# Attention with keys on the partitions, maxima by transpose and product, denominators from ones in the values

## The chip, the cores and the metric

The kernel runs on eight cores of one Trainium2 chip. Each core computes 128 of the 1024 output rows and shares nothing with the others while it runs. The metric is the device time of the slowest core in microseconds (us).

## The reference, cut to what matters

One layer with three branches (latent attention, a short convolution, a recurrence) that are gated, merged and added to the input. The change is in the attention: 1280 keys (1024 tokens and 256 of the context), 8 heads, 64 values a head, float32.

```python
def softmax_attention(q, k, v):
    s = jnp.einsum('bqhd,bkhd->bhqk', q, k) * ATTN_SCALE
    p = jax.nn.softmax(s, axis=-1)
    return jnp.einsum('bhqk,bkhd->bqhd', p, v)
```

## The kernel before

A core runs phases one after the other, with a barrier of all engines between them: start, project, recurrence, settle, attention, gate_branches, merge_out. Each engine has its program written out by hand, in order, and waits on named semaphores.

Settle makes what attention reads: normalised latents (`kvn`, `qn`), the values of all heads (`keep.values`, ten tiles of 128 keys by 512, copied by ScalarE at L1440), and the gate products (L1360). GpSimd makes constants (L1448, L1449) and then a gain (L1453 to L1456).

Attention (L1511) handles one head at a time, OWN = 128 queries against NTOK = 1280 keys in NT = 10 tiles. On TensorE:

- `keys(p, k)` (L1561): the keys of a pair of heads into `k_ps`, one of the KKV = 2 depth slices per call, in pieces of 512, 512 and 256 keys. ScalarE copies each head's half to `keep.keys` (L1627).
- `queries(h)` (L1569): 128x128, three depth slices. VectorE multiplies it by the rotation into `q` (L1657).
- `scores(h)` (L1579): `q` is the weight and the keys move, so `s_ps` has queries on the partitions and 1280 keys in a row.
- `turn(h, n)` (L1587): transposes of the probabilities, ten per head in groups of 4, 4 and 2; ScalarE copies them out (L1637).
- `outputs(h)` (L1594): ten products, values (64 columns) as weights, turned probabilities moving.

VectorE takes the row maximum (L1662, L1663), ScalarE the exponential with its sum (L1631), VectorE the reciprocal of the sum and the scaling (L1667, L1668), and at the end the copy to `keep.mixed` (L1681). There is one `s_ps`: scores of the next head wait for the exponential of this one. Every float32 product stands in the trace as two MATMUL records and two LDWEIGHTS records, a transpose as one of each.

TensorE's order is the loop at L1605: scores of the next head, two turns, one slice of keys of a later pair (for h up to 4), the last turn, queries of head h + 2 (for h up to 5), outputs of this head. In the text a head "with keys" is such a pass of the loop with h = 0 to 4.

Of the kernel before, what the change touches and what calls it, by code (L numbers as in the profile page):

```python
# [1275 lines left out]
def settle(nc, sem, io, keep, stack):  # L1276
# [8 lines left out]
    gain, prod = map(four, ("gn_gain", "gn_prod"))  # L1285
# [32 lines left out]
    with nc.Block() as block:  # L1318
# [33 lines left out]
        def _(pe):  # L1352
# [44 lines left out]
            nc.tensor.matmul(flat(head_sum), head_ones, flat(gain[:]), start=True, stop=True).then_inc(bonus_mm, 1)  # L1397
# [16 lines left out]
        def _(act):  # L1414
# [23 lines left out]
            for t in range(NT):  # L1438
                act.wait_ge(v_mm, t + 1)
                nc.scalar.activation(keep.values[:, t, :], v_ps[t % 2], ACT.Copy).then_inc(v_done, 1)  # L1440
# [4 lines left out]
        def _(pool):  # L1445
            link = Link(pool_link, pool)
            nc.gpsimd.tensor_tensor(prod[:], rk[:, T_K:T_K + PAIRS, 0:OWN], keep.r[:, 0:PAIRS, :], ALU.mult).then_inc(prod_done, 1)
# [5 lines left out]
            link(nc.gpsimd.tensor_tensor(gain[:], gn_th[:, 0], gn_th[:, 1], ALU.add))  # L1453
            link(nc.gpsimd.tensor_tensor(gain[:], gain[:], across(slope[:]), ALU.mult))
            link(nc.gpsimd.tensor_tensor(gain[:], gain[:], across(offset[:]), ALU.add))
            nc.gpsimd.tensor_tensor(gain[:], gain[:], prod[:], ALU.mult).then_inc(gain_done, 1)  # L1456
# [54 lines left out]
def attention(nc, sem, io, keep, stack):  # L1511
# [4 lines left out]
    q = sb("q", [P, 2, OWN])  # L1516
    probs, turned = sb("probs", [P, 2, NTOK]), sb("probs_turned", [P, 2, NT, P])
    top, total = sb("top", [P, 2, 1]), sb("total", [P, 2, 1])
    s_ps, k_ps, small_ps = ps("s_ps", [P, 3 * 512]), ps("k_ps", [P, 3 * 512]), ps("turn_ps", [P, 2, 4, P])
    first_in = [sem(f"gb_first{b}") for b in range(2)]  # L1520
    names = ("q_mm", "q_done", "k_mm", "k_done", "s_mm", "top_done", "exp_done", "probs_done", "turn_mm", "turn_done", "o_mm", "o_done", "link")
    S = {n: sem(f"at_{n}") for n in names}
    TURNS = [(0, 4), (4, 8), (8, NT)]

    SMALL = [("queries", 0, 0), ("queries", 1, 0)]
    for h in range(HEADS):
        SMALL += [("turn", h, n) for n in range(len(TURNS))]
        SMALL += [("queries", h + 2, 0)] if h + 2 < HEADS else []
        SMALL += [("outputs", h, 0)]
    bank_of = lambda kind, h, n=0: small_ps[:, SMALL.index((kind, h, n)) % 2]  # L1530

    def freed(eng, kind, h, n=0):

        i = SMALL.index((kind, h, n)) - 2
        if i >= 0:
            kind, h, n = SMALL[i]
            if kind == "queries":
                eng.wait_ge(S["q_done"], h + 1)
            elif kind == "turn":
                eng.wait_ge(S["turn_done"], h * len(TURNS) + n + 1)  # L1540
            else:
                eng.wait_ge(S["o_done"], h + 1)

    rows_of = lambda e: slice(e * NOPE, (e + 1) * NOPE)
    with nc.Block() as block:
# [9 lines left out]
        def _(pe):  # L1555
            def keys(p, k):
# [6 lines left out]
                if k == KKV - 1:  # L1563
                    last.then_inc(S["k_mm"], 1)

            def queries(h):
                freed(pe, "queries", h)
                for k in range(KQ):
                    last = nc.tensor.matmul(bank_of("queries", h)[:, 0, :], uq[:, h, k * P:(k + 1) * P], keep.qn[:, k, :],  # L1569
                                            start=k == 0, stop=k == KQ - 1)  # L1570
                last.then_inc(S["q_mm"], 1)

            def scores(h):
                pe.wait_ge(S["q_done"], h + 1)
                pe.wait_ge(S["k_done"], h + 1)
                if h:
                    pe.wait_ge(S["exp_done"], h)
                for a, b in pieces_of(NTOK):
                    last = nc.tensor.matmul(s_ps[:, a:b], q[:, h % 2, :], keep.keys[:, h % 2, a:b], start=True, stop=True)  # L1579
                last.then_inc(S["s_mm"], 1)  # L1580

            def turn(h, n):
                a, b = TURNS[n]
                pe.wait_ge(S["probs_done"], h + 1)
                freed(pe, "turn", h, n)
                for t in range(a, b):
                    last = nc.tensor.transpose(bank_of("turn", h, n)[:, t - a, :], probs[:, h % 2, t * P:(t + 1) * P], keep.ident[:])  # L1587
                last.then_inc(S["turn_mm"], 1)

            def outputs(h):  # L1590
# [5 lines left out]
                last.then_inc(S["o_mm"], 1)  # L1596

            for k in range(KKV):
                keys(0, k)
# [3 lines left out]
            keys(1, 0)  # L1603

            for h in range(HEADS):  # L1605
                if h + 1 < HEADS:
                    scores(h + 1)
                turn(h, 0)
                turn(h, 1)

                p, k = (h + 1) // 2 + 1, 1 - h % 2
                if p < PAIRS:
                    keys(p, k)
                turn(h, 2)
                if h + 2 < HEADS:
                    queries(h + 2)
# [3 lines left out]
        def _(act):  # L1620
# [21 lines left out]
            for h in range(HEADS):  # L1642
                for n in range(len(TURNS)):
                    turn(h, n)
                if h + 1 < HEADS:
                    exponentials(h + 1)
                if h % 2 == 0 and h + 2 < HEADS:
                    keys(h + 2)
                    keys(h + 3)

        @block.vector
        def _(dve):
            link = Link(S["link"], dve)

            def queries(h):
                dve.wait_ge(S["q_mm"], h + 1)
                nc.vector.tensor_tensor(q[:, h % 2, :], bank_of("queries", h)[:, 0, :], keep.rope_q[:, h % 2, :],  # L1657
                                        ALU.mult).then_inc(S["q_done"], 1)
# [402 lines left out]
```

## Time and profile before

| | us |
|---|---|
| median of 3 runs | 826.2 (826.01 to 827.75) |
| the profiled execution | 832.85 |
| its span, slowest core (core 6) | 831.2 |
| spans of the eight cores | 814.4 to 831.2 |
| attention on core 6, first weight load to the last copy | 663.21 to 740.13 |

The profiled execution is itself 6.65 us above the median. Busy shares over the span are TensorE 87%, VectorE 50%, ScalarE 37% and GpSimd 13%. In the traces "PE" is TensorE's products and "PEld" its weight loads, "DVE" is VectorE, "ACT" ScalarE and "POOL" GpSimd. A product's record lasts until its data has left the array, so records in a row overlap: 128 columns are 273 ns long, but the next one starts about 110 ns after it. "PEclk" is the granted clock of TensorE: 1.00 is 2.4 GHz, 0.50 is 1.2 GHz, and a number between them is a stretch with some of each.

### The profile page before, as it was taken

The page shows a single profiled execution, that of the slowest core. Times are in us where ns is not written, and L with a number is a line of the kernel's source. Part 1 is how long each engine was busy: PE and PEld are TensorE (multiplying, and loading weights), DVE is VectorE, ACT ScalarE, POOL GpSimd, SP SyncE. Part 2 cuts the span into 40 slices and gives each one's busy share as a digit, 9 for nine tenths or more (in the row PEclk, how much of TensorE's full clock was granted, in tenths as well). Part 3 has the DMA queues.
Part 4 walks back from the last instruction along what each step waited for, and adds up shares of the span by engine and source line. Part 5 has one row for each costly group of instructions (what it writes and reads, how often), then busy time and mean ns, then how long its engine had stood idle before and what let it go on. Part 6 is the DMA issues. An engine that isn't in the chain of part 4 may idle for free. (4 is left out here: it accounts for less than half of the span.)

```text
span 831.2 us, 20009 instructions; the slowest of 8 cores (814.4 to 831.2 us)
## 1 busy us (share of the span) xinstructions
PE 727.3 (87%) x8580; PEld 545.9 (66%) x8580; DVE 419.0 (50%) x992; ACT 307.6 (37%) x668; POOL 106.0 (13%) x205
## 2 busy tenths in 40 slices
PE   5967999999999486898998987787989999979996
PEld 1234777788888326787887877676534367779842
DVE  1379448771101253889898987862380033332231
ACT  3454112210200054777767776632332144420101
POOL 8614211121210200000000001000304000000000
PEclk9978999999999797999999999999799999999999
DMA  8930110011031451000000021000669090019550
GB/s 262 341 114 24 51 50 26 26 34 44 25 108 57 133 153 51 2 4 5 3 4 3 4 83 51 4 2 3 229 195 328 28 344 12 1 44 301 216 225 25
DMA packets 16891, 75.14 MB, mean 90 GB/s; under 512 B 1826, under 2 KB 2082, under 8 KB 14500
## 3 DMA queue, kind: packets, MB, share of 16 engines
q1 hardware_dynamic: 16372, 71.90, 26.5%
q10 hardware_dynamic: 432, 1.97, 0.7%
q8 instruction: 68, 1.11, 0.6%
q14 instruction: 19, 0.16, 0.1%
HBM read 71.37 MB, written 2.49 MB: 89 GB/s over the span
## 5 line engine op out<-in xcount | busy, mean ns | idle before, releaser
L393 PE MATMUL in_ps<-h_hi,in_hi 128*128 128x512 f32 (+1 forms) x312 | 80.1, 366 | 8.9 <-ACT h_hi L523 8.9
L393 PE MATMUL in_ps<-h_lo,in_hi 128*128 128x512 f32 (+1 forms) x312 | 79.4, 363 | 3.4 <-POOL h_lo L482 1.7
L393 PE MATMUL in_ps<-h_hi,in_lo 128*128 128x512 f32 (+1 forms) x312 | 78.9, 362 | 0.0
L393 PEld LDWEIGHTS in_ps<-h_hi,in_hi 128*128 128x128 f32 x312 | 52.8, 190 | 19.3 <-ACT h_hi L523 10.2
L393 PEld LDWEIGHTS in_ps<-h_lo,in_hi 128*128 128x128 f32 x312 | 52.3, 190 | 15.2 <-DVE h_lo L426 3.5
L393 PEld LDWEIGHTS in_ps<-h_hi,in_lo 128*128 128x128 f32 x312 | 52.5, 190 | 9.8 <-POOL in_lo L476 0.5
L476 POOL TENSOR_TENSOR in_lo<-in_raw,in_hi 128x1024 fp32r<-128x1024 f32 x13 | 32.0, 2464 | 153.6 <-ACT in_hi L496 153.6
L496 ACT ACTIVATE in_hi<-in_raw 128x1024 fp32r<-128x1024 f32 x13 | 13.8, 1058 | 94.1 <-PE in_ps L393 90.0
L710 PE MATMUL w_ps<-xm,raw 64*64 64x64 f32 x1248 | 44.8, 222 | 3.9 <-DVE xm L1027 3.4
L710 PEld LDWEIGHTS w_ps<-xm,raw 64*64 64x64 f32 x1248 | 40.3, 137 | 6.5 <-DVE xm L1027 6.1
L1733 PE MATMUL gb_ps<-h_own,rk 128*128 128x128 f32 (+1 forms) x352 | 39.7, 275 | 1.1 <-PEq L1895 1.1
L1733 PEld LDWEIGHTS gb_ps<-h_own,rk 128*128 128x128 f32 x352 | 39.5, 192 | 1.3 <-issue 1.3
L972 DVE COPY_PREDICATED block<-m_block,raw 128x64 f32<-128x64 uint8 x104 | 23.8, 229 | 29.8 <-ACT raw L867 27.1
L677 PE MATMUL front_ps<-wda,up 128*64 128x128 f32 x416 | 29.0, 299 | 11.1 <-ACT wda L815 8.6
L224 PE MATMUL mod_ps<-wm,silu 128*2 128x512 f32 x64 | 30.3, 618 | 9.1 <-DMA wm<-wm_dram 9.1
L1259 POOL COPY v_st<-rk 128x512 f32<-128x512 f32 x13 | 8.0, 613 | 227.4 <-PE front_ps L693 227.2
L468 DVE RECIPROCAL kk_factor<-kk_factor 128x512 f32<-128x512 f32 (+1 forms) x12 | 33.8, 2820 | 5.8 <-ACT kk_factor L510 5.7
L700 PE MATMUL xt_ps<-xt,wp 64*64 64x64 f32 x832 | 29.9, 221 | 6.8 <-DVE wp L1017 6.7
L825 ACT ACTIVATE th<-front_ps,half_bias 128x128 f32<-128x128 f32 x104 | 29.5, 366 | 13.0 <-PE front_ps L677 13.0
L677 PEld LDWEIGHTS front_ps<-wda,up 128*64 128x64 f32 x416 | 25.6, 151 | 12.3 <-ACT wda L815 8.8
L1657 DVE TENSOR_TENSOR q<-turn_ps,rope_q 128x128 f32<-128x128 f32 x8 | 2.3, 292 | 61.0 <-PE turn_ps L1569 61.0
L700 PEld LDWEIGHTS xt_ps<-xt,wp 64*64 64x64 f32 x832 | 26.3, 134 | 9.1 <-DVE wp L1017 8.6
(285 smaller groups left out, 1407.8 us busy)
## 6 DMA issues: line engine op xcount, KB each, us to landing
rk<-w_in_dram SPq DMA_DIRECT2D x22, 512.0 KB, 6.3
wm<-wm_dram SPq DMA_DIRECT2D x8, 1024.0 KB, 19.4
in_raw<-w_in_dram SPq DMA_DIRECT2D x16, 512.0 KB, 3.8
rk<-w_merge_dram SPq DMA_DIRECT2D x3, 2048.0 KB, 11.6
gate_raw<-w_merge_dram SPq DMA_DIRECT2D x3, 2048.0 KB, 13.0
br_w<-w_merge_dram SPq DMA_DIRECT2D x6, 1024.0 KB, 14.1
x_in<-x_dram SPq DMA_DIRECT2D x10, 512.0 KB, 22.4
po_w<-w_out_dram SPq DMA_DIRECT2D x1, 4096.0 KB, 15.7
```

What stands on the lines that cost most here:

```text
L224: last = nc.tensor.matmul(mod_ps[0:2, a:e], keep.silu[:, k, :], wm[:, k % RAWS, a:e], start=k == 0, stop=k == KD - 1)
L393: last = nc.tensor.matmul(out_ps[:, b, a:e], w[:, b, k * P:(k + 1) * P], h[:, k, a:e], start=k == 0 and w is w_hi and h is hi, stop=k == K ...
L468: link(nc.vector.reciprocal(root, root))
L476: nc.gpsimd.tensor_tensor(w_lo[:, n % 2, :], raw[:, n % RAWS, :], w_hi[:, n % 2, :].bitcast(F32), ALU.subtract).then_inc(w_lo_done, 1)
L496: nc.scalar.activation(w_hi[:, n % 2, :], raw[:, n % RAWS, :], ACT.Copy).then_inc(w_hi_done, 1)
L677: last = nc.tensor.matmul(front_wide[feats(e), m, p, :], keep.up[:, m, at:at + HEAD], turned if e else wda[:, m, :], start=True, stop=True)
L700: last = nc.tensor.matmul(out[rows(x), h, :], lhs[rows(x), h, :], rhs[rows(x), h, :], start=True, stop=True)
L710: last = nc.tensor.matmul(w_ps[rows(x), h, :], raw[v % 2][rows(x), h // PAIRS, 0, h % PAIRS, :], xm[rows(x), h, :], start=True, stop=True)
L825: last = nc.scalar.activation(th[:, m, p, :], front_wide[:, m, p, :], ACT.Tanh, scale=0.5, bias=keep.half_bias[:, i:i + 1])
L972: nc.vector.copy_predicated(block[:].rearrange("p (e u) t -> p e u t", e=2), keep.m_block[:, :, at].rearrange("p (e u) t -> p e u t", e=2) ...
L1259: nc.gpsimd.tensor_copy(v_st[:], seg(rk, slice(T_V, T_V + PAIRS), v)).then_inc(v_done, 1)
L1733: last = nc.tensor.matmul(place(c, t), raw[n % RAWS][:, k * P:(k + 1) * P], h, start=k == 0, stop=k == KD - 1)
```

## The change

- `scores`: the keys of a tile are now the weight and `q` moves. `s_ps` holds keys on the partitions, ten tiles of 128 queries. The probabilities are then already in the layout that `outputs` reads, and the ten transposes per head and their copies are gone.
- The maximum. `key_maximum` takes, for each partition and query, the maximum over the ten tiles (reads with a stride of 128 elements, writes 128x128). `turn_peaks` transposes that, `maximum` reduces it to one value per query and multiplies the identity by it, `spread_top` multiplies the diagonal by a matrix of ones, which puts each query's maximum on all partitions. `lower` copies that out and subtracts it from the scores (128x1280) into `probs`; ScalarE takes the exponential in place.
- The denominator. `keep.values` gets 64 ones between the two heads of a pair, so `outputs` has 128 weight columns, 64 of values and 64 of ones: half of `o_ps` is the output, the other half the sum, and `normalise` divides at the end (reciprocal of 64x128 and a multiplication).
- `scores` of the next head wait for `lower`, no longer for the exponential. Two more constants are made by GpSimd in settle, and two of settle's buffers lie in an unused part of `rk`, since the values need more room.

```diff
-    gain, prod = map(four, ("gn_gain", "gn_prod"))
+    gain, prod = (rk[:, T_V + 2 + b, OWN + PAIRS * P:OWN + 2 * PAIRS * P].rearrange("p (u t) -> p u t", t=P) for b in range(2))
...
-                nc.scalar.activation(keep.values[:, t, :], v_ps[t % 2], ACT.Copy).then_inc(v_done, 1)
+                nc.scalar.activation(keep.values[:, t, :, 0:3:2, :], v_ps[t % 2].rearrange("p (a b c) -> p a b c", b=2, c=HEAD), ACT.Copy).then_inc(v_done, 1)
...
+            nc.gpsimd.memset(keep.values[:, :, :, 1, :], 1.0)
+            nc.gpsimd.memset(keep.all_ones[:], 1.0)
...
+    s_t = s_ps[:, 0:NTOK].rearrange("p (t q) -> p t q", q=P)
+    q_ps, high_ps = small_ps[:, 0, 0, :], small_ps[:, 0, 1, :]
+    peaks_ps, o_ps = small_ps[:, 1, 0, :], small_ps[:, 1, 1, :]
...
+    def values_and_ones(t, h):
+        return keep.values[:, t, h // 2, h % 2:h % 2 + 2, :]
...
             def queries(h):
-                freed(pe, "queries", h)
+                if h:
+                    pe.wait_ge(S["q_done"], h)
+                if h >= 2:
+                    pe.wait_ge(S["lower_done"], h - 1)
...
-                    pe.wait_ge(S["exp_done"], h)
-                for a, b in pieces_of(NTOK):
-                    last = nc.tensor.matmul(s_ps[:, a:b], q[:, h % 2, :], keep.keys[:, h % 2, a:b], start=True, stop=True)
+                    pe.wait_ge(S["lower_done"], h)
+                for t in range(NT):
+                    last = nc.tensor.matmul(s_t[:, t, :], keep.keys[:, h % 2, t * P:(t + 1) * P], q[:, h % 2, :], start=True, stop=True)
                 last.then_inc(S["s_mm"], 1)
-            def turn(h, n):
-                a, b = TURNS[n]
-                pe.wait_ge(S["probs_done"], h + 1)
-                freed(pe, "turn", h, n)
-                for t in range(a, b):
-                    last = nc.tensor.transpose(bank_of("turn", h, n)[:, t - a, :], probs[:, h % 2, t * P:(t + 1) * P], keep.ident[:])
-                last.then_inc(S["turn_mm"], 1)
+            def turn_peaks(h):
+                pe.wait_ge(S["peaks_done"], h + 1)
+                if h >= 2:
+                    pe.wait_ge(S["o_done"], h - 1)
+                nc.tensor.transpose(peaks_ps, peaks[:], keep.ident[:]).then_inc(S["peaks_mm"], 1)
+            def spread_top(h):
+                pe.wait_ge(S["diag_done"], h + 1)
+                pe.wait_ge(S["q_done"], min(h + 2, HEADS))
+                nc.tensor.matmul(high_ps, keep.all_ones[:], high[:], start=True, stop=True).then_inc(S["high_mm"], 1)
             def outputs(h):
-                freed(pe, "outputs", h)
-                pe.wait_ge(S["turn_done"], (h + 1) * len(TURNS))
+                pe.wait_ge(S["exp_done"], h + 1)
+                pe.wait_ge(S["top_done"], min(h + 2, HEADS))
+                if h:
+                    pe.wait_ge(S["o_done"], h)
                 for t in range(NT):
-                    last = nc.tensor.matmul(bank_of("outputs", h)[rows_of(h % 2), 0, :], keep.values[:, t, h * HEAD:(h + 1) * HEAD],
-                                            turned[:, h % 2, t, :], start=t == 0, stop=t == NT - 1)
+                    last = nc.tensor.matmul(o_ps, values_and_ones(t, h), probs[:, h % 2, t, :], start=t == 0, stop=t == NT - 1)
...
             for k in range(KKV):
-                keys(0, k)
+                keys(0, k, PIECES)
             queries(0)
             queries(1)
             scores(0)
-            keys(1, 0)
+            keys(1, 0, PIECES)
+            turn_peaks(0)
+            spread_top(0)
             for h in range(HEADS):
                 if h + 1 < HEADS:
                     scores(h + 1)
-                turn(h, 0)
-                turn(h, 1)
+                if h + 2 < HEADS:
+                    queries(h + 2)
                 p, k = (h + 1) // 2 + 1, 1 - h % 2
                 if p < PAIRS:
-                    keys(p, k)
-                turn(h, 2)
-                if h + 2 < HEADS:
-                    queries(h + 2)
+                    keys(p, k, PIECES[0:1])
+                if h + 1 < HEADS:
+                    turn_peaks(h + 1)
+                if p < PAIRS:
+                    keys(p, k, PIECES[1:])
+                if h + 1 < HEADS:
+                    spread_top(h + 1)
                 outputs(h)
...
-                act.wait_ge(S["top_done"], h + 1)
-                nc.scalar.activation(probs[:, h % 2, :], s_ps[:, 0:NTOK], ACT.Exp, scale=SCALE, bias=top[:, h % 2, :],
-                                     accum_out=total[:, h % 2, :]).then_inc(S["exp_done"], 1)
-            def turn(h, n):
-                a, b = TURNS[n]
-                act.wait_ge(S["turn_mm"], h * len(TURNS) + n + 1)
-                nc.scalar.activation(turned[:, h % 2, a:b, :], bank_of("turn", h, n)[:, 0:b - a, :], ACT.Copy).then_inc(S["turn_done"], 1)
+                act.wait_ge(S["lower_done"], h + 1)
+                nc.scalar.activation(probs[:, h % 2], probs[:, h % 2], ACT.Exp, scale=SCALE).then_inc(S["exp_done"], 1)
             keys(0)
             keys(1)
             exponentials(0)
             for h in range(HEADS):
-                for n in range(len(TURNS)):
-                    turn(h, n)
-                if h + 1 < HEADS:
-                    exponentials(h + 1)
                 if h % 2 == 0 and h + 2 < HEADS:
                     keys(h + 2)
                     keys(h + 3)
+                if h + 1 < HEADS:
+                    exponentials(h + 1)
...
+            def key_maximum(h):
+                dve.wait_ge(S["s_mm"], h + 1)
+                nc.vector.reduce_max(peaks[:], s_t.rearrange("p t q -> p q t"), AX.X).then_inc(S["peaks_done"], 1)
             def maximum(h):
-                dve.wait_ge(S["s_mm"], h + 1)
-                link(nc.vector.reduce_max(top[:, h % 2, :], s_ps[:, 0:NTOK], AX.X))
-                nc.vector.tensor_scalar(top[:, h % 2, :], top[:, h % 2, :], -SCALE, None, ALU.mult).then_inc(S["top_done"], 1)
+                dve.wait_ge(S["peaks_mm"], h + 1)
+                nc.vector.reduce_max(top[:], peaks_ps, AX.X).then_inc(S["top_done"], 1)
+                dve.wait_ge(S["top_done"], h + 1)
+                nc.vector.tensor_scalar(high[:], keep.ident[:], top[:], None, ALU.mult).then_inc(S["diag_done"], 1)
+            def lower(h):
+                dve.wait_ge(S["high_mm"], h + 1)
+                if h >= 2:
+                    dve.wait_ge(S["o_mm"], h - 1)
+                link(nc.vector.tensor_copy(level[:, 0, :], high_ps))
+                nc.vector.tensor_tensor(probs[:, h % 2], s_t, level[:].broadcast_to([P, NT, P]), ALU.subtract).then_inc(S["lower_done"], 1)
             def normalise(h):
-                dve.wait_ge(S["exp_done"], h + 1)
-                link(nc.vector.reciprocal(total[:, h % 2, :], total[:, h % 2, :]))
-                nc.vector.tensor_scalar(probs[:, h % 2, :], probs[:, h % 2, :], total[:, h % 2, :], None,
-                                        ALU.mult).then_inc(S["probs_done"], 1)
+                e = h % 2
+                dve.wait_ge(S["o_mm"], h + 1)
+                link(nc.vector.reciprocal(share[rows_of(e)], o_ps[rows_of(1 - e)]))
+                nc.vector.tensor_tensor(keep.mixed[rows_of(e), 0, h // 2, :], o_ps[rows_of(e)], share[rows_of(e)],
+                                        ALU.mult).then_inc(S["o_done"], 1)
             queries(0)
             queries(1)
+            key_maximum(0)
             maximum(0)
+            lower(0)
             for h in range(HEADS):
-                normalise(h)
+                if h + 1 < HEADS:
+                    key_maximum(h + 1)
+                if h + 2 < HEADS:
+                    queries(h + 2)
                 if h + 1 < HEADS:
                     maximum(h + 1)
-                if h + 2 < HEADS:
-                    queries(h + 2)
-                dve.wait_ge(S["o_mm"], h + 1)
-                nc.vector.tensor_copy(keep.mixed[rows_of(h % 2), 0, h // 2, :],
-                                      bank_of("outputs", h)[rows_of(h % 2), 0, :]).then_inc(S["o_done"], 1)
+                    lower(h + 1)
+                normalise(h)
...
-            keep.keys, keep.values = sb("keys", [P, 2, NTOK]), sb("values", [P, NT, W])
+            keep.keys, keep.values = sb("keys", [P, 2, NTOK]), sb("values", [P, NT, PAIRS, 3, HEAD])
+            keep.all_ones = sb("all_ones", [P, P])
```

On TensorE, in the pass of the loop for h = 0, before (`ident` is the identity; a name behind the arrow first moves, the second is the weight):

```order
L1579 MATMUL s_ps<-keys,q 128x512 x2
L1579 MATMUL s_ps<-keys,q 128x256
L1587 MATMUL turn_ps<-ident,probs 128x128 x8
L1561 MATMUL k_ps<-kvn,uk 128x512 x2
L1561 MATMUL k_ps<-kvn,uk 128x256
L1587 MATMUL turn_ps<-ident,probs 128x128 x2
L1569 MATMUL turn_ps<-qn,uq 128x128 x3
L1594 MATMUL turn_ps<-probs_turned,values 64x128 x10
```

and the same pass after:

```order
L1573 MATMUL s_ps<-q,keys 128x128 x10
L1563 MATMUL turn_ps<-qn,uq 128x128 x3
L1552 MATMUL k_ps<-kvn,uk 128x512
L1580 MATMUL turn_ps<-ident,peaks 128x128
L1552 MATMUL k_ps<-kvn,uk 128x512
L1552 MATMUL k_ps<-kvn,uk 128x256
L1585 MATMUL turn_ps<-high,all_ones 128x128
L1593 MATMUL turn_ps<-probs,values 128x128 x10
```

Ten transposes became one, queries moved ahead of the keys, and the keys are split around the one transpose.

On VectorE, the first rows of attention before:

```order
L1657 TENSOR_TENSOR q<-turn_ps,rope_q 128x128 x2
L1662 TENSOR_REDUCE top<-s_ps 128x1
L1663 TENSOR_SCALAR top<-top 128x1
L1667 RECIPROCAL total<-total 128x1
L1668 TENSOR_SCALAR probs<-probs,total 128x1280
```

and after:

```order
L1654 TENSOR_TENSOR q<-turn_ps,rope_q 128x128 x2
L1658 TENSOR_REDUCE peaks<-s_ps 128x128
L1662 TENSOR_REDUCE top<-turn_ps 128x1
L1664 TENSOR_SCALAR high<-ident,top 128x128
L1670 COPY level<-turn_ps 128x128
L1671 TENSOR_TENSOR probs<-s_ps,level 128x1280
```

Between scores and the next scores stand five operations of VectorE with a transpose and a product of TensorE between them, where two and one of ScalarE stood.

## Rows read from the trace of the kernel before

**Rows 1.** Span and mean granted clock of the slowest core.

```profile
core 6: 831.2 us, clock 0.961
```

**Rows 2.** Busy time by stretch, core 6: stretch and its length, busy time (instructions), PEclk.

```profile
683.44:692.03 8.59, 8.59 (x49) 6.18 (x48) 3.18 (x6) 3.96 (x6) 0.00 (x0) 1.00 0.34 136
717.79:725.01 7.22, 6.88 (x44) 5.10 (x43) 3.17 (x6) 3.95 (x6) 0.00 (x0) 1.00 0.01 2
...
732.00:735.70 3.70, 1.50 (x10) 1.05 (x10) 1.24 (x3) 1.47 (x3) 0.00 (x0) 1.00 0.00 0
735.70:739.90 4.20, 4.04 (x20) 3.82 (x20) 0.06 (x1) 0.00 (x0) 0.00 (x0) 0.59 0.00 0
```

**Rows 3.** Timeline of one head with keys: start, length, engine, what.

```profile
683.46 2.40 PE L1579 MATMUL s_ps<-keys,q 128*128 128x512 f32 x6
...
685.90 1.49 DVE L1662 TENSOR_REDUCE top<-s_ps 128x1 f32<-128x1280 f32 x1 [1.07 <-PE s_ps L1579]
...
688.83 0.75 PEld L1569 LDWEIGHTS turn_ps<-qn,uq 128*128 128x128 f32 x6
...
689.70 2.16 PEld L1594 LDWEIGHTS turn_ps<-probs_turned,values 128*64 128x64 f32 x20
...
692.03 0.30 PEld L1579 LDWEIGHTS s_ps<-keys,q 128*128 128x128 f32 x2 [0.17 <-issue]
```

**Rows 4.** Groups of instructions on VectorE: busy us, mean ns of one.

```profile
L1662 DVE TENSOR_REDUCE top<-s_ps 128x1 f32<-128x1280 f32 x8 | 11.9, 1492 | 9.6 <-PE s_ps L1579 9.6
L1668 DVE TENSOR_SCALAR probs<-probs,total 128x1280 f32<-128x1280 f32 x8 | 7.1, 887 | 0.3
L1867 DVE SCALAR_TENSOR_TENSOR mg_term<-kk,mg_br_ps 128x512 f32<-128x512 f32 x4 | 2.8, 688 | 10.1 <-PE mg_br_ps L1815 10.1
L1681 DVE COPY mixed<-turn_ps 64x128 f32<-64x128 f32 x8 | 2.3, 288 | 21.6 <-PE turn_ps L1594 21.6
```

**Rows 5.** Timeline, the start of attention.

```profile
671.41 2.31 PE L1561 MATMUL k_ps<-kvn,uk 128*128 128x512 f32 x6
...
673.33 1.33 ACT L1631 ACTIVATE probs<-s_ps,top 128x1280 f32<-128x1280 f32 x1 [3.03 <-DVE top L1663]
...
674.86 0.30 PEld L1579 LDWEIGHTS s_ps<-keys,q 128*128 128x128 f32 x2 [1.54 <-issue]
```

**Rows 6.** Timeline, the last head and the next phase.

```profile
729.62 2.37 PE L1594 MATMUL turn_ps<-probs_turned,values 128*64 128x128 f32 x20 [0.56 <-ACT probs_turned L1637]
...
733.35 1.09 PE L1587 MATMUL turn_ps<-ident,probs 128*128 128x128 f32 x8 [1.37 <-DVE probs L1668]
...
735.76 4.04 PE L1594 MATMUL turn_ps<-probs_turned,values 128*64 128x128 f32 x20 [0.57 <-ACT probs_turned L1637]
...
740.90 1.19 PEld L1733 LDWEIGHTS gb_ps<-h_own,rk 128*128 128x128 f32 x10 [1.35 <-issue]
```

**Rows 7.** Timeline of settle on core 6: two gate products, a reciprocal and the constants' slot.

```profile
587.42 1.26 POOL L1453 TENSOR_TENSOR gn_gain<-gn_th 128x512 f32<-128x512 f32 x1 [3.65 <-ACT gn_th L1422]
...
610.75 7.03 PE L1360 MATMUL settle_ps<-rk,h_own 128*128 128x512 f32 x16
...
616.06 0.95 DVE L1500 RECIPROCAL ql_root<-ql_root 128x128 f32<-128x128 f32 x1
...
620.72 10.07 PE L1360 MATMUL settle_ps<-gate_raw,h_own 128*128 128x512 f32 x16 [2.95 <-DMA gate_raw<-w_merge_dram]
```

**Rows 8.** Core 0, busy time by stretch: a wait in settle, its last head.

```profile
611.40:614.20 2.80, 0.01 (x2) 0.00 (x1) 2.12 (x4) 0.60 (x1) 0.00 (x0) 1.00 1.03 226
614.20:618.00 3.80, 3.80 (x9) 1.81 (x10) 0.00 (x0) 0.00 (x0) 0.00 (x0) 1.00 1.04 209
...
722.50:726.20 3.70, 1.53 (x11) 1.06 (x10) 1.24 (x3) 1.47 (x3) 0.00 (x0) 1.00 0.00 0
726.20:729.00 2.80, 2.37 (x20) 2.16 (x20) 0.29 (x1) 0.00 (x0) 0.00 (x0) 1.00 0.00 0
```

**Rows 9.** Timeline in the recurrence: four fills by GpSimd.

```profile
504.97 1.92 POOL L1264 MEMSET kk<- 128x512 f32 x4
```

More of the change, by code:

```diff
@@ L1396, in _ @@
             pe.wait_ge(gain_done, 1)
-            nc.tensor.matmul(flat(head_sum), head_ones, flat(gain[:]), start=True, stop=True).then_inc(bonus_mm, 1)
+            nc.tensor.matmul(flat(head_sum), head_ones, flat(gain), start=True, stop=True).then_inc(bonus_mm, 1)
             gates(2)
@@ L1452, in _ @@
             pool.wait_ge(prod_done, 1)
[L1453 to L1456, printed above, removed]
+            link(nc.gpsimd.tensor_tensor(gain, gn_th[:, 0], gn_th[:, 1], ALU.add))
+            link(nc.gpsimd.tensor_tensor(gain, gain, across(slope[:]), ALU.mult))
+            link(nc.gpsimd.tensor_tensor(gain, gain, across(offset[:]), ALU.add))
+            nc.gpsimd.tensor_tensor(gain, gain, prod, ALU.mult).then_inc(gain_done, 1)
             pool.wait_ge(kr_in, KR_LOADS * 16)
@@ L1515, in attention @@
     uq, uk = keep.uq, keep.uk
-    q = sb("q", [P, 2, OWN])
-    probs, turned = sb("probs", [P, 2, NTOK]), sb("probs_turned", [P, 2, NT, P])
-    top, total = sb("top", [P, 2, 1]), sb("total", [P, 2, 1])
+    q, probs = sb("q", [P, 2, OWN]), sb("probs", [P, 2, NT, P])
+    top, peaks, high = sb("top", [P, 1]), sb("peaks", [P, P]), sb("high", [P, P])
+    share, level = sb("share", [P, P]), sb("level", [P, 1, P])
     s_ps, k_ps, small_ps = ps("s_ps", [P, 3 * 512]), ps("k_ps", [P, 3 * 512]), ps("turn_ps", [P, 2, 4, P])
+    s_t = s_ps[:, 0:NTOK].rearrange("p (t q) -> p t q", q=P)
+    q_ps, high_ps = small_ps[:, 0, 0, :], small_ps[:, 0, 1, :]
+    peaks_ps, o_ps = small_ps[:, 1, 0, :], small_ps[:, 1, 1, :]
     first_in = [sem(f"gb_first{b}") for b in range(2)]
-    names = ("q_mm", "q_done", "k_mm", "k_done", "s_mm", "top_done", "exp_done", "probs_done", "turn_mm", "turn_done", "o_mm", "o_done", "link")
+    names = ("q_mm", "q_done", "k_mm", "k_done", "s_mm", "peaks_done", "peaks_mm", "top_done", "diag_done", "high_mm", "lower_done",
+             "exp_done", "o_mm", "o_done", "link")
     S = {n: sem(f"at_{n}") for n in names}
[L1523 to L1542, printed above, removed]
     rows_of = lambda e: slice(e * NOPE, (e + 1) * NOPE)
+    def values_and_ones(t, h):
+        return keep.values[:, t, h // 2, h % 2:h % 2 + 2, :]
     with nc.Block() as block:
@@ L1555, in _, with keys @@
         def _(pe):
-            def keys(p, k):
+            def keys(p, k, pieces):
                 if p and k == 0:
                     pe.wait_ge(S["k_done"], 2 * p)
-                for a, b in pieces_of(NTOK):
+                for a, b in pieces:
                     last = nc.tensor.matmul(k_ps[:, a:b], uk[:, p, k * P:(k + 1) * P], keep.kvn[:, k, a:b],
                                             start=k == 0, stop=k == KKV - 1)
-                if k == KKV - 1:
+                if k == KKV - 1 and b == NTOK:
                     last.then_inc(S["k_mm"], 1)
             def queries(h):
-                freed(pe, "queries", h)
+                if h:
+                    pe.wait_ge(S["q_done"], h)
+                if h >= 2:
+                    pe.wait_ge(S["lower_done"], h - 1)
                 for k in range(KQ):
-                    last = nc.tensor.matmul(bank_of("queries", h)[:, 0, :], uq[:, h, k * P:(k + 1) * P], keep.qn[:, k, :],
+                    last = nc.tensor.matmul(q_ps, uq[:, h, k * P:(k + 1) * P], keep.qn[:, k, :],
                                             start=k == 0, stop=k == KQ - 1)
@@ L1576, in scores @@
                 if h:
-                    pe.wait_ge(S["exp_done"], h)
-                for a, b in pieces_of(NTOK):
-                    last = nc.tensor.matmul(s_ps[:, a:b], q[:, h % 2, :], keep.keys[:, h % 2, a:b], start=True, stop=True)
+                    pe.wait_ge(S["lower_done"], h)
+                for t in range(NT):
+                    last = nc.tensor.matmul(s_t[:, t, :], keep.keys[:, h % 2, t * P:(t + 1) * P], q[:, h % 2, :], start=True, stop=True)
                 last.then_inc(S["s_mm"], 1)
-            def turn(h, n):
-                a, b = TURNS[n]
-                pe.wait_ge(S["probs_done"], h + 1)
-                freed(pe, "turn", h, n)
-                for t in range(a, b):
-                    last = nc.tensor.transpose(bank_of("turn", h, n)[:, t - a, :], probs[:, h % 2, t * P:(t + 1) * P], keep.ident[:])
-                last.then_inc(S["turn_mm"], 1)
+            def turn_peaks(h):
[7 more added lines that the diff above has]
+                nc.tensor.matmul(high_ps, keep.all_ones[:], high[:], start=True, stop=True).then_inc(S["high_mm"], 1)
             def outputs(h):
-                freed(pe, "outputs", h)
-                pe.wait_ge(S["turn_done"], (h + 1) * len(TURNS))
+                pe.wait_ge(S["exp_done"], h + 1)
+                pe.wait_ge(S["top_done"], min(h + 2, HEADS))
+                if h:
+                    pe.wait_ge(S["o_done"], h)
                 for t in range(NT):
-                    last = nc.tensor.matmul(bank_of("outputs", h)[rows_of(h % 2), 0, :], keep.values[:, t, h * HEAD:(h + 1) * HEAD],
-                                            turned[:, h % 2, t, :], start=t == 0, stop=t == NT - 1)
+                    last = nc.tensor.matmul(o_ps, values_and_ones(t, h), probs[:, h % 2, t, :], start=t == 0, stop=t == NT - 1)
                 last.then_inc(S["o_mm"], 1)
+            PIECES = pieces_of(NTOK)
             for k in range(KKV):
-                keys(0, k)
+                keys(0, k, PIECES)
             queries(0)
@@ L1665, in normalise @@
-            def normalise(h):
-                dve.wait_ge(S["exp_done"], h + 1)
-                link(nc.vector.reciprocal(total[:, h % 2, :], total[:, h % 2, :]))
-                nc.vector.tensor_scalar(probs[:, h % 2, :], probs[:, h % 2, :], total[:, h % 2, :], None,
-                                        ALU.mult).then_inc(S["probs_done"], 1)
+                if h >= 2:
+                    dve.wait_ge(S["s_mm"], h - 1)
+                nc.vector.tensor_tensor(q[:, h % 2, :], q_ps, keep.rope_q[:, h % 2, :], ALU.mult).then_inc(S["q_done"], 1)
```

5 lines of the change are left out of this document (2 added, 3 removed).

## The prediction

> **What bounds the kernel now.** I read the spans of the cores first, then busy time by stretch, then the timeline of one head, then the groups on VectorE. Core 6 is the slowest [rows 1], so its stages set the time. A head with keys takes 8.59 us and TensorE is busy for all of it. Without keys (h = 5) it is 7.22 us with 6.88 busy [rows 2]. So the attention is bound by TensorE, except in the last head, where it is busy for 1.50 of 3.70 us. VectorE (3.18 us of 8.59) and ScalarE (3.96) run beside it. Removing products from TensorE shortens the phase only if nothing else becomes the longest chain, and that is the question here.
>
> **What one product costs.** Weights of 128 columns: a load is 0.19 long (two in 0.30 are 0.11 apart), and six take 0.75, so (0.75 - 0.19) / 5 = 0.112 us from one record to the next. Weights of 64 columns: twenty in 2.16, some 0.107 apart [rows 3]. Six key records last 2.31 and the last of them runs on about 0.17 after the next could start, so a slice of keys is 2.14: 0.86 for the first piece and 1.28 for the other two [rows 5]. A reader starts 0.2 after the last record's successor could.
>
> **Part 1, scores and outputs.** Scores were six records in 2.40, less the 0.17: 2.2 us. They become 20 x 0.112 = 2.24, the same. Outputs go from 20 x 0.107 = 2.14 to 20 x 0.112 = 2.24, so +0.1. The Trainium skill ("TensorE: Matmul & The Clock Gate", section on LDWEIGHTS) says that a weight load's time goes by its number of columns, whatever the rows; by that alone twice the columns would double the loads of `outputs`. The rows here have the loads hidden beside the products at 128 columns, so I take 0.1. What goes is ten transposes a head.
>
> **Part 2, a head with keys after the change.** TensorE's stream is 2.24 scores + 0.67 queries + 0.86 keys + 0.11 transpose + 1.28 keys + 0.22 spread + 2.24 outputs = 7.62. Against it stands the chain, with the first score load at 0 and its stream from 0.11. Scores end at 2.35 and VectorE starts at 2.55. The trace has no strided maximum with 128 results. The nearest row is the maximum over the same 1280 elements, 1.49 [rows 4]; I take it. That gives 4.04, the load of the transpose at 4.09 and its stream at 4.20. TensorE got there at 3.88, so it stands for 0.32. Then keys to 5.59 and spread to 5.81. In their shadow lie the rest of the transpose, the small maximum (0.29, like the 0.288 copy [rows 4]) and the diagonal (0.2: 0.887 for 1280 columns, so mostly fixed cost [rows 4]), ready at about 5.0. The spread's data are there at 6.0, the copy is 0.29, the subtraction (PSUM and SBUF in) has its nearest row in 0.688 for 512 columns; from it to the maximum's 1.49 for 1280 the slope is that of one operation, so I take 1.49 [rows 4]: 7.83, next score load 7.88. TensorE ends outputs at 8.05, next load 7.94. **Both limits are within 0.1 us of each other.** I take 8.0. With the 0.17 pause ahead of scores [rows 3] it is 8.15, and if the wait at the transpose vanished, 7.7. The saving is 8.59 - 8.0 = 0.59 a head, 0.44 to 0.89, times five: **-2.95** (-2.2 to -4.4).
>
> **Part 3, a head without keys (h = 5).** Nothing lies between transpose and spread, so the chain is bare. Diagonal at 5.0, spread data at 5.5, copy and subtraction to 7.36, next scores at 7.45 to 7.6, against 7.22 [rows 2]: **+0.3**.
>
> **Part 4, the last two heads.** Same chain for scores(7), `lower` ends at 7.36, the exponential (1.33 [rows 5]) at 8.7. But `outputs(7)` also waits for `normalise(6)`, whose reciprocal is 0.95 [rows 7] where a copy stood: outputs(6) are read at 7.8, + 0.95 + 0.29 = 9.06. So outputs(7) load at 9.1, are readable at 11.6, and with reciprocal and product the phase ends at 12.9. Before: from the scores load at 725.01 to outputs(7) at 735.76 + 2.40 at full clock + 0.3 is 13.5: **-0.6**.
>
> **Part 5, the start.** Scores(1) waited for maximum and exponential of head 0 and loaded at 674.86 [rows 5]. Now: maximum over keys to 673.2, transpose at 673.65 behind the keys, readable 673.95, small maximum and diagonal to 674.5, spread readable 675.05, copy and subtraction to 676.9. Scores(1) load at 676.95: **+2.1**.
>
> **Part 6, nothing.** GpSimd fills 2560 + 128 more columns, 5.3 x 0.48 = 2.5 us [rows 9], in a slot where it waits 3.65 [rows 7]. If that cover were gone, 2.5 us would fall on the gain behind it, which TensorE takes up after the first gate products, over 15 us later (the product before it on TensorE ends at 610 [rows 7]). ScalarE's 24 copies of turned probabilities go; it was busy 3.96 of 8.59 us [rows 2] and is no bound.
>
> **Sum at full clock:** 2.1 - 2.95 + 0.3 - 0.6 = **-1.1 us**, bounds -3.0 to +0.2. That is 825.1 against the median, within what a measurement can tell from no change (0.2%, 1.65 us).
>
> **Part 7, the clock.** The change leaves three stretches where TensorE has almost nothing. (a) At the start, 673.8 to 677.0, three records in 3.3 us. (b) In the pass for h = 6, no queries and no keys: three records in 3.0 us. (c) Between the last outputs and the next phase: 1.10 us before (739.80 to 740.90 [rows 6]), and 0.95 more for the reciprocal, so 2.05. What such a stretch does, rows show on both sides. On core 6 2.95 us idle brought the level to 1.2 GHz and sixteen products took 10.07 instead of 7.03: +3.0 [rows 7]. 3.7 us with 1.50 busy did the same and the last outputs took 4.04 instead of 2.40: +1.6 [rows 2, 6]. On core 0 2.79 idle cost nothing, and 3.70 with 1.53 busy neither [rows 8]. So each is worth 0 to 3.0; where it falls, I take 1.65, the size of the nearer row. Eight cores run, each with its own luck, and the slowest counts. Two falls on the deciding core: **+3.3 us**. The same skill page says that the array stands at half clock by default and activity releases it; the trace agrees (0.59 after the idle stretch [rows 2]).
>
> **Total:** -1.1 + 3.3 = +2.2, 826.2 + 2.2 = **828.4**. Against the profiled execution itself, which already holds one such fall in attention (1.6): 832.85 - 1.1 - 1.6 + 3.3 = 833.4.
>
> **The rivals.**
> - *One fall* (0.22): 825.1 + 1.65 = 826.7. For it: core 0 had none in a stretch of 3.70 us with 1.53 busy. Against it: the stretches are thinner than that one.
> - *No fall* (0.15): 825.1. This is the other side of my forecast; it decides if TensorE keeps 2.4 GHz over three records in 3.3 us, and the rows of core 0 speak for it.
> - *The chain is shorter than worked out* (0.20): the wait at the transpose vanishes and heads with keys run at TensorE's 7.7, -4.4 instead of -2.95, with no fall or one: 822.0 to 824.5, say 823.6. It holds if VectorE's small operations hand over sooner than my 0.05 to 0.2 each.
> - *The strided maximum is slow* (0.10): each extra us stands in the chain of all eight heads. At twice the row, 3.0, that is 8 x 1.5 = +12, so 837 and more. It turns the sum to a loss from about 0.15 us a maximum. The Trainium skill ("VectorE: DVE Perf Modes", the perf-mode tier table) has one mode only for a tensor reduction, wherever the operand lies, which speaks for 1.49; no run here shows a stride.
> - *Two or more falls*, the forecast (0.33): 827.8 to 830.5.
>
> That the change would not do what it says is no case: the order of instructions shows nine transposes a head gone.
>
> **Chances.** A measurement of this kernel can tell about 0.2% (1.65 us) from no change. Faster (under 824.55): the short chain and a little of no fall, 0.22. Same: one fall and most of no fall, 0.35. Slower: the forecast and the slow maximum, 0.43. The range is 823.0 to 831.5: it leaves out the slow maximum and part of the short chain.
>
> **What would show it.** Key maximum at 1.49 (part 2). 8.0 us from scores to scores with keys, 7.5 without. Scores(1) 13.7 us after the first key load. A granted clock below 1 in or just behind stretches (a), (b), (c) on the slowest core, with 128-column records 0.22 apart instead of 0.11. If the maximum is long, or the clock stays at 1.00 on all cores, the forecast is wrong, and by the sizes above.

## The result and the profile after

| | before | after |
|---|---|---|
| median | 828.74 us (20 runs) | 832.04 us (20 runs) |
| ratio | | 1.0042, 95% interval 1.0022 to 1.0061 |
| the profiled execution | 832.85 | 830.32 |
| attention at full clock, first weight load to last copy | 75.25 | 74.37, from fill_all below |
| attention in the profiles, eight cores | 75.25 on seven, 76.92 on core 6 | 76.0 to 78.5 |
| gate_branches, first weight load to the first product of merge_out | 46.77 | 48.46 to 48.74 |

The change makes the kernel slower by 0.42%, some 3.5 us. The median before is now 828.74, where the three runs shown ahead of the prediction gave 826.2. Both medians take in slower executions in which a die showed a lower clock throughout (six of the 20 before, five of the 20 after, all above 840 us); without them they are 828.05 and 831.51, and every ratio here is formed without such executions. Both profiled executions are single ones and their other phases differ by some us from core to core, so I compare phases, not spans.

In the profile after, the groups on VectorE and TensorE (us busy, mean ns of one) on core 3, the slowest, are:

```profile
L1573 PE MATMUL s_ps<-q,keys 128*128 128x128 f32 x160 | 21.4, 294 | 2.0 <-DVE probs L1671 2.0
...
L1658 DVE TENSOR_REDUCE peaks<-s_ps 128x128 f32<-128x1280 f32 x8 | 11.9, 1492 | 12.5 <-PE s_ps L1573 12.5
L1671 DVE TENSOR_TENSOR probs<-s_ps,level 128x1280 f32<-128x1280 f32 x8 | 11.9, 1491 | 0.3
...
L1676 DVE RECIPROCAL share<-turn_ps 64x128 f32<-64x128 f32 x8 | 7.6, 955 | 5.6 <-PE turn_ps L1593 5.6
...
L1664 DVE TENSOR_SCALAR high<-ident,top 128x128 f32<-128x128 f32 x8 | 2.3, 286 | 0.3
```

The strided maximum is 1492 ns, to the nanosecond the row of the contiguous one [rows 4]. The subtraction is 1491 and the reciprocal 955. So the long operations cost what was taken for them, and of the short ones the diagonal (L1664) is 286 where 200 was taken. The time is in the clock. Stretches of the same core, four of them from one head's score loads to the next head's or to the last outputs (window, its length, then busy us and instructions of PE, PEld, DVE, ACT and POOL, then PEclk, the DMA share and GB/s):

```profile
672.80:683.39 10.59, 10.56 (x55) 9.41 (x56) 4.05 (x6) 3.32 (x3) 0.00 (x0) 0.71 0.81 325
683.39:691.29 7.90, 7.84 (x58) 6.49 (x57) 5.29 (x8) 1.69 (x3) 0.00 (x0) 1.00 0.00 0
714.99:722.57 7.58, 5.96 (x52) 5.58 (x51) 5.29 (x8) 1.69 (x3) 0.00 (x0) 1.00 0.01 2
722.57:731.84 9.27, 5.53 (x46) 4.98 (x45) 6.34 (x9) 2.44 (x2) 0.00 (x0) 1.00 0.00 0
...
736.43:745.00 8.57, 8.54 (x61) 8.57 (x62) 3.40 (x13) 0.28 (x1) 0.00 (x0) 0.80 0.37 111
```

The first is the head behind the start, with keys: 10.59 us at a mean clock of 0.71. The same work at full clock is 7.90 in the next window (8.59 before [rows 2]), and the head without keys (h = 5) is 7.58 in the third (7.22 before [rows 2]). The fourth runs from the last scores to the last outputs, 9.27. The last window is the beginning of gate_branches, at 0.80. The start itself, products of TensorE on core 3 and what ran on VectorE between them:

```profile
664.21 0.94 PE L1563 MATMUL turn_ps<-qn,uq 128*128 128x128 f32 x6 [0.38 <-DVE q L1654]
...
669.37 0.27 PE L1580 MATMUL turn_ps<-ident,peaks 128*128 128x128 f32 x1
669.68 0.29 DVE L1662 TENSOR_REDUCE top<-turn_ps 128x1 f32<-128x128 f32 x1 [0.77 <-PE turn_ps L1580]
670.00 0.28 DVE L1664 TENSOR_SCALAR high<-ident,top 128x128 f32<-128x128 f32 x1
670.34 0.49 PE L1585 MATMUL turn_ps<-high,all_ones 128*128 128x128 f32 x2 [0.70 <-DVE high L1664]
670.87 0.29 DVE L1670 COPY level<-turn_ps 128x128 f32<-128x128 f32 x1 [0.58 <-PE turn_ps L1585]
671.20 1.49 DVE L1671 TENSOR_TENSOR probs<-s_ps,level 128x1280 f32<-128x1280 f32 x1
...
672.83 4.61 PE L1573 MATMUL s_ps<-q,keys 128*128 128x128 f32 x20 [2.00 <-DVE probs L1671]
```

The first line is the queries of head 1, which wait 0.38 us for VectorE. Behind the keys come three records in 3.3 us, and then twenty score records in 4.61 us where the first head's took 2.40. Over the eight cores the clock was down to 1.2 GHz behind the start on six, in the passes h = 5 or 6 on five, and behind the last outputs on all eight: 19 of 24 places. "A fall" below is such a place. No core kept the full clock through attention in this profile, so its length at full clock is taken from a run below that holds the clock.

### The profile page after: what moved, and what is told of

The parts are those of the page before. It is cut to its first block and busy times, and to the rows that moved or that the text cites. A ratio compares the mean times of both kernels' runs of the same rounds, so it can differ in the third digit from the quotient of the medians.

```text
span 828.6 us, 20115 instructions; the slowest of 8 cores (819.7 to 828.6 us)
## 1 busy us (share of the span) xinstructions
PE 727.5 (88%) x8636; PEld 555.6 (67%) x8636; DVE 436.9 (53%) x1008; ACT 295.3 (36%) x636; POOL 108.7 (13%) x207
## 5 line engine op out<-in xcount | busy, mean ns | idle before, releaser
L1744 PE MATMUL gb_ps<-h_own,rk 128*128 128x128 f32 (+1 forms) x352 | 41.4, 281 | 2.1 <-PEq L1906 2.1
L440 DVE COPY rk<-in_ps 64x1280 f32<-64x1280 f32 x8 | 11.9, 1483 | 39.9 <-PE in_ps L393 39.9
```

The lines of the kernel that those rows point to most:

```text
L1744: last = nc.tensor.matmul(place(c, t), raw[n % RAWS][:, k * P:(k + 1) * P], h, start=k == 0, stop=k == KD - 1)
```

## The experiments

All are compared with the kernel before on the same chip. The theory is that the clock costs more than the change saves. The rival is that the longer chain of operations costs it. Each is measured by its ratio to the kernel before and, more sharply, by its phases, which agree to some 0.03 us over the cores where no fall is.

**Unread products in the gaps** (fill_all). In each gap of attention TensorE gets products whose results nobody reads.

```diff
+            def fill(dst, cols):
+                nc.tensor.matmul(dst[:, 0:cols], keep.all_ones[:], keep.kvn[:, 0, 0:cols], start=True, stop=True)
...
             turn_peaks(0)
+            pe.wait_ge(S["q_done"], 2)
+            for _ in range(3):
+                fill(small_ps[:, 0, 2, :], P)
             spread_top(0)
+            for _ in range(8):
+                fill(small_ps[:, 1, 2, :], P)
...
+            fill(k_ps, 512)
+            fill(k_ps, 256)
```

> The changed kernel with extra products whose results nobody reads, put where TensorE stood idle in it: eleven of 128 columns at the start (three between transpose and spread of head 0, eight behind the spread), one or two of 384 to 512 columns in each gap of the passes h = 5 and h = 6, two between the last two outputs, 768 columns behind the last outputs. Nothing is taken away, so no chain gets shorter. Theory (the clock falls in the thin stretches and costs some 4.5 us, while at full clock the change is worth -0.9): granted clock 1.00 through attention and gate_branches on all cores, second scores to third 7.9 on every core (before: up to 10.6), attention 74.4 to 74.8 us, gate_branches back from 48.7 to 46.8, ratio to the kernel before 0.998 to 1.000. Rival (the change's longer chain costs the time, the clock is incidental): the extra products change nothing or add their own time, ratio stays at 1.004 or above.

Measured: ratio 1.0006 (0.9981 to 1.0031). Attention is 74.36 to 74.37 us on every core and gate_branches 47.05 to 47.08. On core 3 the scores behind the start are back at full speed (they begin after 0.21 us of idle instead of 2.00), and the granted clock is 1.00 over the whole attention:

```profile
655.60:730.00 74.40, 73.16 (x480) 57.73 (x480) 42.73 (x64) 20.02 (x16) 0.00 (x0) 1.00 0.29 100
...
667.67 1.95 PE L1597 MATMUL turn_ps<-kvn,all_ones 128*128 128x128 f32 x16
669.84 2.47 PE L1573 MATMUL s_ps<-q,keys 128*128 128x128 f32 x20 [0.21 <-DVE probs L1691]
```

Adding 20 products shortened the attention by 2.9 us on the mean of the eight cores (77.2 to 74.4). No chain got shorter, since the second scores are still at 14.21 us. The idle stretches and with them the clock are the cause in attention, and the longer chain is not. But the whole gained less than expected, and its interval overlaps that of the changed kernel: the last phase now takes 45.2 us from its first product where it took 43.5, because the clock falls at its beginning, on all eight cores:

```profile
773.76 1.95 PE L1769 MATMUL po_gate_ps<-ident,po_wide 128*128 128x128 f32 x16
777.80 12.66 PE L1846 MATMUL mg_br_ps<-br_w,mixed 128*128 128x512 f32 x25 [2.09 <-PEq L1926]
```

This gap was there before (1.8 us) and had no fall on any core of the profile before.

**The same with that gap covered too** (fill_four): two products (512 and 256 columns) behind the last ones of gate_branches.

> fill_all with two more unread products (512 and 256 columns) behind the last products of gate_branches, where in the profile of fill_all the clock fell on all eight cores (merge to the end 45.2 instead of 43.5 us). Theory (each thin stretch has to be covered, and at full clock the change is worth -0.9 in attention and +0.3 at the barrier behind gate_branches): 1.00 on all cores from attention to the end of the merge products, merge to the end 43.5, ratio 0.998 to 1.000. Rival (the fall only moves on to the next idle place, or something else takes 1.6 us): ratio 1.000 to 1.002 as fill_all, with half clock somewhere else behind attention.

Measured: ratio 0.9971 (0.9945 to 0.9997). Attention 74.4, gate_branches 47.3, the last phase 43.45 to 43.49 on all cores, and no fall from the start of attention until after merge_out's products. This interval lies clear of the changed kernel's (from 1.0022), so for the whole kernel, too, the clock is what the change lost. With the clock held it is faster than the kernel before, by 0.29% with an interval that reaches down to 0.03%. By phases it is 0.88 less in attention, 0.55 more to the first product of merge_out (0.28 of it the barrier, below; the rest came with the new products) and 0.1 less behind it, so at full clock only 0.4 us, which is 0.05% and lies inside the interval. Where the rest of the 0.29% would come from is not shown: the profile before has one fall on one of eight cores, 0.2 us on their mean. Whether the kernel before would gain from unread products of its own was not tried.

**The end alone** (fill_c). The same two products as in fill_all behind the last outputs, and no others.

```diff
+            pe.wait_ge(S["k_done"], HEADS)
+            fill(k_ps, 512)
+            fill(k_ps, 256)
```

> The changed kernel with extra products behind the last outputs alone (512 and 256 columns, 1.3 us), whose results nobody reads. Theory (stretch c by itself makes the clock fall on all eight cores for the beginning of gate_branches): gate_branches to merge 46.8 instead of 48.7 us on most cores, the start and the last heads as in the changed kernel, ratio 1.002. Rival (the fall behind attention is a late result of the thin start or of h = 6): 48.7 stays, ratio 1.004.

Measured: ratio 1.0029 (1.0015 to 1.0044). gate_branches is 47.05 to 47.09 on all eight cores instead of 48.7, as the theory has it. Seven cores fell at the start, and on six the last phase fell (45.2), which the expectation did not have. A fall that is avoided here partly comes back one gap later.

**The start alone** (fill_a): only the eleven products around the spread of head 0.

> The changed kernel with extra unread products at the start alone (eleven of 128 columns around the spread of head 0). Theory: second to third scores 7.9 on all eight cores (the changed kernel: 9.2 to 10.6 on six of them), the falls in h = 5 or 6 and behind attention stay (attention 74.4 to 77.7, gate_branches 48.7). Rival (the fall has nothing to do with the start's idle time): some cores still show 9 or more there.

Measured, one execution of 828.79, too little for a ratio: 7.9 us from second to third scores on all eight cores. Falls stay behind it: on four cores in h = 5 or 6 (attention 76.0), on four in gate_branches (48.7, where all eight were expected), on the other four in the last phase (45.2).

**The wait alone, in the kernel before.**

```diff
...
             queries(1)
+            dve.wait_ge(S["s_mm"], 1)
+            link(nc.vector.reciprocal(scrap[:, 0:256], keep.kvn[:, 0, 0:256]))
             maximum(0)
...
```

> The kernel before with one more VectorE operation (a reciprocal of 256 columns, 1.75 us, result unused) ahead of the first maximum, so that the second scores wait 1.75 us longer and TensorE stands idle for 3.1 us instead of 1.4. Theory (a thin stretch of this length makes the clock fall on most cores): attention longer by 1.75 and by 1 to 2.7 more on some five of eight cores, seen as a scores-to-scores time of 9.5 to 11 in place of 8.59 behind the wait, ratio 1.003 to 1.005. Rival (one wait of that size costs only itself): every core +1.75, all later heads at 8.59, ratio 1.002.

Measured: ratio 1.0146 (1.0085 to 1.0207), more than either side expected, but it is formed from three executions that lie far apart (834.5, 836.5 and 847.1). The phases carry the argument. On core 3:

```profile
670.53 2.31 PE L1562 MATMUL k_ps<-kvn,uk 128*128 128x512 f32 x6
675.79 3.36 PE L1580 MATMUL s_ps<-keys,q 128*128 128x512 f32 x6 [2.96 <-ACT probs L1632]
678.95 1.79 PE L1588 MATMUL turn_ps<-ident,probs 128*128 128x128 f32 x8
```

Scores 3.36 instead of 2.40 and turns 1.79 instead of 1.04 us. The pass behind the wait takes 10.27 instead of 8.59 on seven of eight cores, +1.68. So one idle stretch of 3 us does it, without any of the changed work. What I hadn't expected is that seven of the cores fell at the last outputs, six of them for the second time, where the kernel before did so on one: attention 80.1 to 80.4 on the six that fell twice, against 75.25, which is 1.8 of wait and 3.0 to 3.4 of clock. The last phase took 1 us more, and why is open. In the profile that makes 6 us. The interval begins at 7, and what the rest is stays open.

**The end of attention, in the kernel before**: the reciprocal that the change puts there.

```diff
+            nc.vector.reciprocal(keep.scrap[:], keep.kvn[:, 0, 0:P])
```

> The kernel before with one more VectorE operation (a reciprocal of 128 columns, 0.95 us, result unused) behind the last copy, so that the next phase starts 0.95 us later and TensorE is idle for 2.05 instead of 1.10 us. It is the reciprocal that the change puts on the end of attention. Theory: gate_branches takes 48.7 instead of 46.8 us on most cores, ratio 1.003. Rival (0.95 us more of idle do not move the clock, and in the changed kernel it was the thin pass before): +0.95, 46.8 everywhere, ratio 1.001.

Measured: ratio 1.0069 (1.0053 to 1.0085). gate_branches 48.4 to 48.5 on seven of eight cores, 46.77 on the eighth. The beginning of gate_branches on core 2, one of the seven, has its records 0.14 apart on the mean instead of 0.11:

```profile
736.38 9.82 PE L1734 MATMUL gb_ps<-h_own,rk 128*128 128x130 f32 x71 [2.10 <-PEq L1896]
```

The next phase starts 0.97 later. So 0.97 us of VectorE costs 2.6 on each of the seven. Four cores also fell at the last outputs (attention 76.6 to 76.9), which the expectation did not have. Together this is some 3 us on the mean of the cores, 0.97 of idle and the rest clock, where the ratio stands for 5.7 (its interval begins at 4.4). What the rest is stays open.

**The wait that the prediction overlooked** (q1_own). Queries of head 1 get a place of their own.

```diff
+    q_at = lambda h: small_ps[:, 1, 3, :] if h == 1 else q_ps
...
-                if h:
+                if h >= 2:
                     pe.wait_ge(S["q_done"], h)
...
-                    last = nc.tensor.matmul(q_ps, uq[:, h, k * P:(k + 1) * P], keep.qn[:, k, :],
+                    last = nc.tensor.matmul(q_at(h), uq[:, h, k * P:(k + 1) * P], keep.qn[:, k, :],
...
```

> The changed kernel with one thing undone: the queries of head 1 go to a place of their own in PSUM, so that their products don't wait for VectorE to read those of head 0. Theory (the start was mis-sized by this wait, a row of 0.38 us on TensorE in the changed kernel): first key load to second scores 13.9 instead of 14.2 us on every core, all later heads as they were. Rival (ScalarE's copy of the keys releases the first scores, so the wait is hidden, as it was before the change): 14.2 stays.

Measured, one execution of 832.16: second scores at 13.87 us on every core instead of 14.21. The wait is worth 0.34. All eight cores fell in gate_branches (48.7), and two of them again in the last phase (45.2), with no gap covered.

**What the runs point to**: all gaps covered, queries of head 1 apart, and the second slice of the next pair's keys in the start instead of unread products. Pass h = 0 has no keys left and gets seven unread products in their place.

```diff
...
             turn_peaks(0)
+            keys(1, 1, PIECES[2:], False)
             spread_top(0)
+            keys(1, 1, PIECES[0:2], True)
...
```

> What the runs point to: fill_four, with the queries of head 1 in their own place, and the second depth slice of the keys of heads 2 and 3 moved into the idle start instead of unread products (so pass h = 0 has no keys and gets unread products in its gaps). Theory: start -0.3, pass h = 0 7.6 instead of 7.9, attention 73.7 against 75.25 before, clock 1.00 throughout, ratio 0.996 to 0.999, faster than both. Rival (the moved keys only lengthen the start, since scores of head 1 wait for nothing else): second scores at 14.0 or later, attention 74.4, ratio as fill_four.

Measured: ratio 0.9978 (0.9947 to 1.0009). The phases are as expected: second scores at 13.87, pass h = 0 7.58, attention 73.70 to 73.72 on all cores, no fall up to merge_out's products:

```profile
661.90:735.60 73.70, 72.53 (x472) 56.81 (x472) 42.72 (x64) 20.02 (x16) 0.00 (x0) 1.00 0.28 101
736.40:782.00 45.60, 45.60 (x402) 45.15 (x403) 14.75 (x49) 3.73 (x9) 0.00 (x0) 1.00 0.75 254
```

On every core its attention is 1.55 us shorter than the 75.25 of the kernel before at full clock. Whether it beats fill_four the intervals can't tell. That it beats the kernel before is likely but not shown, since its interval reaches 1.0009.

## Why the prediction was right or wrong

**The sign and the cause held; the time itself left the range.** I gave 828.4 with a range to 831.5, and the median is 832.04. Two steps failed. The larger is the base: the sum was put on 826.2, the median of three runs, where 20 runs give 828.74, and nothing in the range stood for an error of the base. That alone is 2.5 of the 3.6 us. The other is a term of the sum, part 7, which took 3.3 us for the clock where the runs show 4.5. As ratios, 1.0027 was forecast and 1.0042 measured.

**Part 1** held: twenty score records take 2.40 to 2.47 us at full clock. The twenty records of outputs take 2.40, with their loads in 2.31, where they took 2.37 to 2.40 with loads in 2.16 [rows 3]. So twice the weight columns in `outputs` cost 0.1 us or less a head and not the double, as the row had it.

**Part 2** was right in its chain and a little low in what it saves: 7.90, not 8.0, so 5 x 0.69 = 3.45 and not 2.95. From one score load to the next the chain was reckoned at 7.88, and it is the limit that counted; the 8.0 gave it a tenth for TensorE's own work, which ends at the same time. The pause of 0.17 ahead of scores is gone. The choice of the contiguous maximum's row for the strided one was exact. The rival of the slow maximum falls with it (1492 ns). The Trainium skill ("VectorE: DVE Perf Modes", the perf-mode tier table) has one mode for a tensor reduction. The trace agrees as far as it goes: 1492 ns with the stride and without.

**Part 3** held: 7.58, +0.36 for 0.3. **Part 4** had the right wait: outputs(7) wait for `normalise(6)`, 9.27 after the scores' load. From there to the last copy it is 13.09 where it was 13.45, so the gain is 0.36, not 0.6.

**Part 5** was mis-sized: +2.56, not +2.1. I listed the waits of the loop, and missed that the same single `q_ps` also makes `queries(1)` wait for VectorE in the start. q1_own gives 0.34 of the missing 0.46. The diagonal, 286 ns where I took 200, is 0.09 of the rest.

**Part 6** missed something small. What the fills in settle cost was not measured by itself. Rows 7 show a gate product that starts at 610.75, and not one that ends at 610. Behind gate_branches the barrier takes 0.28 longer in every kernel built on the change. The barrier has two rounds, and VectorE arrives at the second some 0.4 later, though its last instruction ends no later than before. The cause is open.

**Full clock**: +2.56 - 3.45 + 0.36 - 0.36 = -0.89 by the parts, and -0.88 from 75.25 to 74.37 (forecast -1.1); with the barrier -0.6. The bounds given with the forecast, -3.0 to +0.2, don't follow from its terms. These give -2.6 to -0.4.

**Part 7** is the term that was mis-sized, in the forecast's own direction: two falls of 1.65, 3.3 us. The profile has 2.4 falls a core, 2.86 us in attention and 1.63 in gate_branches, 4.5 in all. Stretch (c), the shortest of the three at a forecast 2.05 us of idle, measured 2.11, and behind it the clock was down on eight of eight cores. -0.6 + 4.5, less the 0.2 that the kernel before loses on the mean of its cores, is +3.7, against 3.5 measured. That two falls is near 2.4 is in part luck, since which of the three stretches would fall was left open. Pricing each fall by itself was the weak point. In the five profiles of kernels built on the change that leave the gap before merge_out uncovered, the last phase fell on 18 of the 20 cores that gate_branches had spared, and on 2 of the 20 that had fallen there.

**The rivals.** No fall and one fall did not happen on any core of the profile. The short chain did not come either: TensorE still stood for the maximum in front of the transpose, and 7.90 is the chain as it was reckoned. The time given for it, up to 824.5, also leaves out its own case with one fall, which by its terms is 825.2.

## What to carry to other kernels

On a kernel whose TensorE is busy throughout, price a change by the idle stretches that it makes as well as by the work that it removes: here nine transposes a head went, attention at full clock was 0.9 us shorter, and three stretches of 2 to 3 us brought TensorE down to a granted 1.2 GHz and cost 4.5. Such a stretch is cheap to cover with unread products (attention 74.4 us), or with work from later in the program and a wait less (73.7), but here the gaps needed it one after the other, up to merge_out. And take the time before from more than three runs, as an error there moves the forecast by its full size. When one PSUM place replaces two, look at the start as well as at the loop for who now waits.

## What was not expected of the hardware

Falls at different places are not independent. With one more wait at the start of attention, the clock fell 60 us later on seven of eight cores, at a place where one of eight fell without it. The gap before merge_out, 2.1 us in the changed kernels, had no fall in the profile after; once the gaps ahead were covered, it fell on all eight cores (45.2 instead of 43.5 us). At 1.8 us, in the kernel before, it had none, though seven of its cores had not fallen ahead of it either, so the length of the gap may count too. Why a fall in one gap goes with none in the next is open. A fall also makes all that follows some 1.65 us later, and whether this shift in time decides was not tried. So the cost of a fall can't be read as that place's own until it has been covered alone.
